# The causal mask of the diagonal block: a vector addition in PSUM instead of a masking product

## Chip, core and metric

The program runs on one core of a Trainium2 chip. The metric is device time in microseconds for one execution, and each kernel is judged by the median of several runs. "The profiled execution" is one further run, recorded by the hardware profiler; all rows shown are of it.

## What is computed

One layer of a decoder trunk for a prompt of 1024 tokens and for 8 samples of 8 tokens. The part that the change touches is the prompt's attention with forget gates, 8 heads of 64 channels, in fp32:

```python
# decay: d = cumsum(log sigmoid(z_f + b_f)) along the tokens, one row for each head
s = jnp.einsum('bqhd,bkhd->bhqk', q, k).astype(jnp.float32) * (HEAD_DIM ** -0.5)
s = s + jnp.transpose(dq, (0, 2, 1))[..., None] - jnp.transpose(dk, (0, 2, 1))[:, :, None, :]
mask = k_pos[None, :] <= q_pos[:, None]
s = jnp.where(mask, s, -jnp.inf)
p = jax.nn.softmax(s, axis=-1)
return jnp.einsum('bhqk,bkhd->bqhd', p.astype(v.dtype), v)
...
```

Around it stand the combined input projection, two other mixers, an output projection, a SwiGLU and two layer norms; later stages of the kernel run them, and the change leaves them as they are.

## The kernel before

Every engine has a program written out by hand, and engines wait for one another on counting semaphores. In the attention stage, which takes from about 121 to 418 us of the profile, the heads are taken two at a time, so there are four **quarters**, p = 0 to 3. Within a quarter there are eight **steps**, i = 0 to 7, one for each block of 128 queries. A step treats two **tiles**, r = 0 and 1, one for each head of the pair; n = 2i + r numbers the tiles of a quarter. A tile of step i has (i + 1) * 128 keys, since keys behind the query block are never computed; only the last 128 columns, the diagonal block, need a mask.

Each operand of a product is split in a high and a low part (`hi`, `lo`, type fp32r), and three products stand for one. In a step, in this order:

- TensorE, `scores(p, i)`: L1880 makes the logits of both tiles. The two heads lie on partitions 0 to 63 and 64 to 127, so that their products run side by side; tile 0 goes to the PSUM tensor psA, tile 1 to psB. Then L1883 adds the mask to the diagonal block by one product for each tile: identity (`identr`) times a matrix `maskr` with -1e30 above the diagonal. L1883 also tells VectorE that the tile is complete (`s_done`).
- VectorE, `scores_max(p, n)`: L1248 adds the decay row (`decay`, in SBUF, loaded by DMA for each tile and quarter) to the logits, writes the sum to `prob` in SBUF and takes the row maximum; L1250 negates it. Then the same for the second tile.
- ScalarE, `exp`: L866 takes the exponential of `prob`, and its row sum.
- VectorE, `normalise`: L1256 and L1257 divide each row by its sum, first tile 0, then tile 1.
- TensorE, `transposes(p, n)`: L1894 transposes the tile, in groups of four blocks, for each tile apart; ScalarE (L881, `pthi`) and VectorE (L1265, `ptlo`, in `pt_low`) copy them out in two parts, and `values(p, i)` (L1911 to L1913) multiplies them with v.

Between these pieces TensorE runs **fill**: pieces of the projection to q, k and v of the next quarter (L1826, L1829 and L1830; transposes of it at L1843 and L1845). VectorE has the matching pieces: L1222 and L1223 split q (`q_s`, `qlo`), L1232 and L1233 split k (`khi`, `klo`). The last quarter has no next one, and so no fill. GpSimd splits the weights (L619, L620) and v (L646, L647) and is otherwise idle here.

The order on TensorE in one step, as the loop has it: the transposes of tile 2i, a piece of fill, the transposes of tile 2i + 1, a piece of fill, `scores` of step i + 1, another piece of fill, `values` of step i. VectorE runs `pt_low` and a fill piece for each tile, and after the odd one `scores_max` of both tiles of step i + 1, `normalise` of both, and one more fill piece. Engines run their instructions in the order of the program. A call `link(x)` makes the engine wait until x is complete before it takes the next instruction; the semaphore is `dve_link` on VectorE. The decay row of tile r for the next quarter is loaded by ScalarE's queue once the old row was read for the last time (`mx_done`).

Of the kernel before, what the change touches and what calls it, by code (L numbers as in the profile page):

```python
# [22 lines left out]
F32 = mybir.dt.float32  # L23
F32R = mybir.dt.float32r
I32 = mybir.dt.int32
ALU = mybir.AluOpType
ACT = mybir.ActivationFunctionType

P = 128
# [70 lines left out]
def build(nc, a, out):  # L100
    with ExitStack() as ctx:
        def sem(name):
            return ctx.enter_context(nc.semaphore(name))
# [26 lines left out]
        identr = keep("identr", [P, P], F32R)  # L130
        maskr = keep("maskr", [P, P], F32R)
# [138 lines left out]
        GP = [psA, psB]  # L270
# [7 lines left out]
        def flat(ps):  # L278
            return ps[:, :, :].rearrange("p a b -> p (a b)")
# [26 lines left out]
        s = {n: sem(n) for n in names}  # L306
# [840 lines left out]
        def _(dve):  # L1147
            link = Links(dve, s["dve_link"])
            V = nc.vector
# [87 lines left out]
            def scores_max(p, n):  # L1237

                r, i = n % 2, n // 2
                w = (i + 1) * P  # L1240
                if n < 2:
                    dve.wait_ge(s[f"decay{r}_in"], p * 16 + 16)
                dve.wait_ge(s["s_done"], p * NTILE + (n + 1))
                if n >= 2:
                    dve.wait_ge(s["tr_done"], p * NG + (LAST_GROUP[n - 2] + 1))
                elif p:
                    dve.wait_ge(s["tr_done"], (p - 1) * NG + (LAST_GROUP[NTILE - 2 + n] + 1))
                link(V.tensor_tensor_reduce(prob[n % 2][:, 0:w], flat(GP[n % 2])[:, 0:w], decay[:, r, 0:w],  # L1248
                                            1.0, NEG, ALU.add, ALU.max, rowmax[:, n % 2:n % 2 + 1]))
                V.tensor_scalar(negmax[:, n % 2:n % 2 + 1], rowmax[:, n % 2:n % 2 + 1], -1.0, None,  # L1250
                                ALU.mult).then_inc(s["mx_done"], 1)
# [26 lines left out]
            for n in range(2):  # L1278
                scores_max(0, n)
            for n in range(2):  # L1280
                normalise(0, n)
            for p in range(HP):
                fill = qkv(p + 1) if p + 1 < HP else iter(())
                for n in range(NTILE):
                    pt_low(p, n)
                    next(fill, None)
                    if n % 2 == 0:
                        continue
                    ahead = (p, n + 1) if n + 1 < NTILE else (p + 1, 0)
                    for r in range(2 if ahead[0] < HP else 0):  # L1290
                        scores_max(ahead[0], ahead[1] + r)
                    for r in range(2 if ahead[0] < HP else 0):
                        normalise(ahead[0], ahead[1] + r)
                    next(fill, None)
# [98 lines left out]
            with dve.Fori(0, NT // 2) as half:  # L1393
                link.enter(half, 18)
                for e in range(2):
                    i = half * 2 + e
# [46 lines left out]
            for j, g in enumerate(POOL_ORDER):  # L1443
# [5 lines left out]
                x, xs = pb, ps0  # L1449
                for k, (y, ys) in enumerate(((w1, ps1), (w2, ps2), (w1, ps1), (w2, ps2))[:g + 1]):  # L1450
# [4 lines left out]
                    x, xs = y, ys  # L1455
# [246 lines left out]
        def _(pe):  # L1702
            mm, tr = nc.tensor.matmul, nc.tensor.transpose
# [31 lines left out]
            for k in range(KD):  # L1735
                m = tr(mi[0][:, k * NCOND:(k + 1) * NCOND], c9s[:, k * P:(k + 1) * P], ident[0:NCOND, 0:NCOND])
# [4 lines left out]
            for k in range(NT):  # L1741
                m = tr(psA[:, 0, k * DB * PST:(k + 1) * DB * PST], stok[:, k * P:(k + 1) * P], ident[0:DB * PST, 0:DB * PST])
            m.then_inc(s["setup_tr"], 1)
            for k in range(NT):
                m = tr(psA[:, 1, k * 2 * DB:(k + 1) * 2 * DB], ctok[:, k * P:(k + 1) * P], ident[0:2 * DB, 0:2 * DB])
            m.then_inc(s["setup_tr"], 1)
            pe.wait_ge(s["x_in"], 48)
            for g in range(18):
                if g >= 3:
                    pe.wait_ge(s["x_act" if (g - 3) % 2 else "x_dve"], (g - 3) // 2 + 1)  # L1750
                for j in range(4):
                    if g < 16:
                        m = tr(psB[:, g % 3, j * P:(j + 1) * P], xtok[:, 4 * (g % 2) + j, (g // 2) * P:(g // 2 + 1) * P], ident[:, :])
                    else:
                        k = 4 * (g - 16) + j
                        m = tr(psB[:, g % 3, j * NS:(j + 1) * NS], xtok[0:NS, QT, k * P:(k + 1) * P], ident[0:NS, 0:NS])
# [29 lines left out]
            for k in range(KD):  # L1786
                pe.wait_ge(s["hlo_done"], k + 1)
                for slot, ps, done in ((U_F, psB, "gemm_done"), (U_QKV, psA, "q_done")):
                    for c in range(3):
                        at, o = slice(c * CH, (c + 1) * CH), ps[:, c, 0:CH]  # L1790
                        m = mm(o, whi[slot][:, k, :], hhi[:, k, at], start=k == 0, stop=False)
# [3 lines left out]
                        m = mm(o, wlo[slot][:, k, :], hhi[:, k, at], start=False, stop=k == KD - 1)  # L1795
# [66 lines left out]
            def scores(p, i):  # L1862
                qhi, qlo, khi, klo = qk[p % 2]
                q = slice(i * P, (i + 1) * P)
                if i == 0:
                    pe.wait_ge(s["ql_done"], 3 * p + 3)
                    pe.wait_ge(s["kl_done"], p + 1)
                    if p:
                        pe.wait_ge(s["mx_done"], p * NTILE)
                    else:  # L1870
                        pe.wait_ge(s["tok_copied"], 6)
                else:
                    pe.wait_ge(s["mx_done"], p * NTILE + 2 * i)
                for c in range(0, (i + 1) * P, 512):
                    k = slice(c, min(c + 512, (i + 1) * P))
                    diag = k.stop == (i + 1) * P
                    for x, y in ((qhi, khi), (qhi, klo), (qlo, khi)):
                        for r in range(2):
                            rows = slice(HD * r, HD * r + HD)
                            mm(GP[r][:, c // 512, 0:k.stop - c], x[rows, q], y[rows, k],  # L1880
                               start=x is qhi and y is khi, stop=x is qlo and not diag)
                for r in range(2):
                    mm(GP[r][:, i * P // 512, i * P % 512:i * P % 512 + P], identr[:, :], maskr[:, :],  # L1883
                       start=False, stop=True).then_inc(s["s_done"], 1)

            def transposes(p, n):
                pe.wait_ge(s["pn_done"], p * NTILE + (n + 1))
# [35 lines left out]
            pe.wait_ge(s["lf_copied"], 2)  # L1923

            scores(0, 0)
            for p in range(HP):
                fill = qkv(p + 1) if p + 1 < HP else iter(())
                for n in range(NTILE):
                    transposes(p, n)
                    next(fill, None)  # L1930
                    if n % 2 and n + 1 < NTILE:
                        scores(p, n // 2 + 1)
                    elif n % 2 and p + 1 < HP:
                        scores(p + 1, 0)
                    if n % 2:
                        next(fill, None)
                        values(p, n // 2)
# [96 lines left out]
            for i in range(NT):  # L2034
                own, product = GP[i % 2], GP[(i + 1) % 2]
# [256 lines left out]
```

## Time and profile before

| | us |
|---|---|
| median of 3 runs | 2172.08 (2167.89 to 2176.71) |
| the profiled execution's own time | 2174.6 |
| its span, first to last instruction | 2173.0 |
| the attention stage in it, about | 297 |
| TensorE's mean granted clock over the span, as a share of 2.4 GHz | 0.972 |

The profile names engines PE (TensorE products), PEld (TensorE's weight loads), DVE (VectorE), ACT (ScalarE), POOL (GpSimd) and SP (the engine that issues most DMAs). L1248 is line 1248 of the kernel. In a row of the timeline stand the start and the length in us, then engine, line, operation, what it writes and reads, and the shapes; in brackets at the end the idle time of the engine ahead of the instruction, and what ended it. A row of several equal instructions has their number behind an x.

### The profile page before, as it was taken

The page shows a single profiled execution, that of the slowest core. Times are in us where ns is not written, and L with a number is a line of the kernel's source. Part 1 is how long each engine was busy: PE and PEld are TensorE (multiplying, and loading weights), DVE is VectorE, ACT ScalarE, POOL GpSimd, SP SyncE. Part 2 cuts the span into 40 slices and gives each one's busy share as a digit, 9 for nine tenths or more (in the row PEclk, how much of TensorE's full clock was granted, in tenths as well). Part 3 has the DMA queues.
Part 4 walks back from the last instruction along what each step waited for, and adds up shares of the span by engine and source line. Part 5 has one row for each costly group of instructions (what it writes and reads, how often), then busy time and mean ns, then how long its engine had stood idle before and what let it go on. Part 6 is the DMA issues. An engine that isn't in the chain of part 4 may idle for free.

```text
span 2173.0 us, 32999 instructions
## 1 busy us (share of the span) xinstructions
PE 2035.1 (94%) x13046; PEld 1931.0 (89%) x13046; DVE 790.9 (36%) x1423; ACT 389.1 (18%) x700; POOL 628.6 (29%) x482
## 2 busy tenths in 40 slices
PE   4988998788899999999999999999999999999996
PEld 3878887544599999999999998999999999999996
DVE  2445556533100032201712557234233423442226
ACT  1434445312110000000110134200000000000003
POOL 5031111132222222222332624423232323222223
PEclk9999999889999999999999999999999999999998
DMA  9232112267533112223111221111111111111112
GB/s 297 90 100 60 31 40 80 80 200 250 160 110 94 39 49 78 79 77 87 46 40 49 94 77 30 39 49 39 48 39 48 43 44 48 39 48 39 49 30 83
DMA packets 175721, 164.18 MB, mean 76 GB/s; under 512 B 15134, under 2 KB 139506, under 8 KB 175499
## 3 DMA queue, kind: packets, MB, share of 16 engines
q1 hardware_dynamic: 153307, 132.50, 20.0%
q0 software_dynamic: 6144, 17.01, 2.5%
q10 hardware_dynamic: 16184, 13.46, 2.1%
q8 instruction: 61, 1.00, 0.2%
q14 instruction: 25, 0.20, 0.0%
HBM read 149.03 MB, written 14.03 MB: 75 GB/s over the span
## 4 chain that ended last, share of the span: by engine, by line
PE 83%; DVE 6%; DMA 3%; SPq 3%; ACT 2%; issue 2%; POOL 1%; ACTq 0%; POOLq 0%; DVEq 0%
PE psA L1717 11%; PE psA L1721 10%; PE psA L1723 10%; PE psB L1723 10%; PE psB L1721 10%; PE psB L1717 10%; DMA kpage<-in_cache_k 2%; PE psB L1983 2%; PE psB L1826 2%; PE psB L1829 1%; PE psB L1830 1%; PE ps L1894 1%; PE psA L1880 1%; DVE prob L1248 1%; PE ps L1949 1%
## 5 line engine op out<-in xcount | busy, mean ns | idle before, releaser
L619 POOL CAST whi<-raw 128x1024 fp32r<-128x1024 f32 x131 | 136.0, 1038 | 1174.8 <-PE psA L1717 566.9
L620 POOL TENSOR_TENSOR wlo<-raw,whi 128x1024 fp32r<-128x1024 f32 x131 | 319.8, 2441 | 10.5
L1717 PE MATMUL psA<-hhi,whi 128*128 128x364 f32 x1008 | 222.7, 329 | 1.4 <-issue 1.4
L1721 PE MATMUL psA<-hlo,whi 128*128 128x364 f32 x1008 | 222.7, 329 | 0.0
L1723 PE MATMUL psA<-hhi,wlo 128*128 128x364 f32 x1008 | 222.7, 329 | 0.0
L1723 PE MATMUL psB<-hhi,wlo 128*128 128x364 f32 x960 | 212.0, 329 | 0.0
L1721 PE MATMUL psB<-hlo,whi 128*128 128x364 f32 x960 | 212.0, 329 | 0.0
L1717 PE MATMUL psB<-hhi,whi 128*128 128x364 f32 x960 | 211.2, 328 | 0.0
L1602 DVE TENSOR_TENSOR ft<-psB,sil 128x1092 f32<-128x1092 f32 x22 | 28.5, 1295 | 406.0 <-PE psB L1723 399.6
L1717 PEld LDWEIGHTS psA<-hhi,whi 128*128 128x128 f32 x1008 | 174.2, 188 | 2.1 <-issue 1.7
L1723 PEld LDWEIGHTS psA<-hhi,wlo 128*128 128x128 f32 x1008 | 175.3, 188 | 0.0
L1721 PEld LDWEIGHTS psA<-hlo,whi 128*128 128x128 f32 x1008 | 174.9, 188 | 0.0
L1723 PEld LDWEIGHTS psB<-hhi,wlo 128*128 128x128 f32 x960 | 167.0, 188 | 0.0
L1717 PEld LDWEIGHTS psB<-hhi,whi 128*128 128x128 f32 x960 | 166.4, 188 | 0.1
L1721 PEld LDWEIGHTS psB<-hlo,whi 128*128 128x128 f32 x960 | 166.5, 188 | 0.0
L1114 ACT CAST ahi<-ft 128x1092 fp32r<-128x1092 f32 x22 | 24.3, 1106 | 464.3 <-PE psB L1723 312.5
L1826 PE MATMUL psB<-hhi,whi 128*128 128x364 f32 x216 | 76.3, 353 | 7.1 <-DVE qlo L1223 4.8
L1717 PE MATMUL psB<-ahi,whi 128*128 128x364 f32 x369 | 81.5, 329 | 1.2 <-DVE alo L1471 1.2
L1723 PE MATMUL psB<-ahi,wlo 128*128 128x364 f32 x369 | 81.5, 329 | 0.0
L1721 PE MATMUL psB<-alo,whi 128*128 128x364 f32 x369 | 81.4, 329 | 0.0
L1717 PE MATMUL psA<-ahi,whi 128*128 128x364 f32 x363 | 81.1, 332 | 0.0
L1723 PE MATMUL psA<-ahi,wlo 128*128 128x364 f32 x363 | 80.0, 328 | 0.0
(418 smaller groups left out, 3647.0 us busy)
## 6 DMA issues: line engine op xcount, KB each, us to landing
raw<-in_w_in SPq DMA_DIRECT2D x53, 512.0 KB, 4.0
raw<-in_w_gate_up SPq DMA_DIRECT2D x44, 512.0 KB, 3.8
kpage<-in_cache_k SPq DMA_DIRECT2D x64, 256.0 KB, 4.1
vpage<-in_cache_v POOLq DMA_DIRECT2D x64, 256.0 KB, 4.0
ada_late<-in_ada_w SPq DMA_DIRECT2D x8, 2048.0 KB, 8.1
raw<-in_w_down SPq DMA_DIRECT2D x22, 512.0 KB, 3.8
ada<-in_ada_w SPq DMA_DIRECT2D x4, 2048.0 KB, 17.2
x_keep<-xt SPq DMA_DIRECT2D x1, 4368.0 KB, 13.8
```

The source lines that it names most:

```text
L619: link(nc.gpsimd.tensor_copy(whi[slot][:, 0:n, :], raw[slot][:, 0:n, :]))
L620: nc.gpsimd.tensor_tensor(wlo[slot][:, 0:n, :], raw[slot][:, 0:n, :], whi[slot][:, 0:n, :].bitcast(F32), ALU.subtract).then_inc(s["w_split ...
L1114: nc.scalar.copy(to, ft[k][:, :]).then_inc(s["fhi_done"], 1)
L1248: link(V.tensor_tensor_reduce(prob[n % 2][:, 0:w], flat(GP[n % 2])[:, 0:w], decay[:, r, 0:w], 1.0, NEG, ALU.add, ALU.max, rowmax[:, n % 2: ...
L1602: V.tensor_tensor(c3(ft[k][:, :]), cols(psB), c3(sil[k][:, :]), ALU.mult).then_inc(s["ft_done"], 1)
L1717: m = mm(ps[:, c, 0:CH], whi[slot][:, b, :], hi[:, k, c * CH:(c + 1) * CH], start=first, stop=False)
L1721: mm(ps[:, c, 0:CH], whi[slot][:, b, :], lo[:, k, c * CH:(c + 1) * CH], start=False, stop=False)
L1723: m = mm(ps[:, c, 0:CH], wlo[slot][:, b, :], hi[:, k, c * CH:(c + 1) * CH], start=False, stop=last)
L1826: m = mm(bank[:, 0:CH], whi[slot][:, k, :], hhi[:, k, at], start=k == 0, stop=False)
L1829: mm(bank[:, 0:CH], whi[slot][:, k, :], hlo[:, k, at], start=False, stop=False)
L1830: m = mm(bank[:, 0:CH], wlo[slot][:, k, :], hhi[:, k, at], start=False, stop=k == KD - 1)
L1983: m = mm(psB[rows, 2, :], ptrs[:, g, rows], vpage[:, half * hpg + g, :], start=g == 0, stop=half == 0 and g == hpg - 1)
```

## The change

The two masking products of each step go. The last of the score products of the diagonal block (`qlo` with `khi`) now closes the sum in PSUM and tells VectorE that the tile is complete. VectorE gets one more instruction for each tile: it adds `maskr`, which lies in SBUF, to the diagonal block in PSUM, in place, and waits for its end by `link` before it takes the row maximum.

```diff
@@ scores_max, on VectorE
                     dve.wait_ge(s["tr_done"], p * NG + (LAST_GROUP[n - 2] + 1))
                 elif p:
                     dve.wait_ge(s["tr_done"], (p - 1) * NG + (LAST_GROUP[NTILE - 2 + n] + 1))
+                own = GP[n % 2][:, i * P // 512, i * P % 512:i * P % 512 + P]
+                link(V.tensor_tensor(own, own, maskr[:, :].bitcast(F32), ALU.add))
                 link(V.tensor_tensor_reduce(prob[n % 2][:, 0:w], flat(GP[n % 2])[:, 0:w], decay[:, r, 0:w],
                                             1.0, NEG, ALU.add, ALU.max, rowmax[:, n % 2:n % 2 + 1]))
@@ scores, on TensorE
-                            mm(GP[r][:, c // 512, 0:k.stop - c], x[rows, q], y[rows, k],
-                               start=x is qhi and y is khi, stop=x is qlo and not diag)
-                for r in range(2):
-                    mm(GP[r][:, i * P // 512, i * P % 512:i * P % 512 + P], identr[:, :], maskr[:, :],
-                       start=False, stop=True).then_inc(s["s_done"], 1)
+                            m = mm(GP[r][:, c // 512, 0:k.stop - c], x[rows, q], y[rows, k],
+                                   start=x is qhi and y is khi, stop=x is qlo)
+                            if diag and x is qlo:
+                                m.then_inc(s["s_done"], 1)
```

The instructions of TensorE around the scores of step 2 in the second quarter, before. The numbers behind names tell buffers of one name apart:

```order
L1880 MATMUL psA<-klo_120,qhi_117 128x384
L1880 MATMUL psB<-klo_120,qhi_117 128x384
L1880 MATMUL psA<-khi_119,qlo_118 128x384
L1880 MATMUL psB<-khi_119,qlo_118 128x384
L1883 MATMUL psA<-maskr,identr 128x128
L1883 MATMUL psB<-maskr,identr 128x128
L1826 MATMUL psB<-hhi,whi_53 128x364
```

In the changed kernel the two rows of L1883 are gone, and the fill of the last row follows the scores directly; nothing else moves on TensorE.

VectorE at the same step, before, with what each instruction waits for. The rows `ISA` are the addition with row maximum (L1248), and the read of its accumulator:

```order
L1248 ISA prob_127,stat<-psA,decay 128x384 [waits tr_done,s_done]
L1248 ISA stat 128x1
L1250 TENSOR_SCALAR stat<-stat 128x1 [waits dve_link]
L1248 ISA prob_128,stat<-psB,decay 128x384 [waits tr_done,s_done]
L1248 ISA stat 128x1
L1250 TENSOR_SCALAR stat<-stat 128x1 [waits dve_link]
L1256 RECIPROCAL stat<-stat 128x1 [waits p_done]
L1257 TENSOR_SCALAR prob_127<-prob_127,stat 128x384 [waits dve_link]
```

And in the changed kernel, whose lines behind the insertion are two higher:

```order
L1249 TENSOR_TENSOR psA<-psA,maskr 128x128 [waits tr_done,s_done]
L1250 ISA prob_127,stat<-psA,decay 128x384 [waits dve_link]
L1250 ISA stat 128x1
L1252 TENSOR_SCALAR stat<-stat 128x1 [waits dve_link]
L1249 TENSOR_TENSOR psB<-psB,maskr 128x128 [waits tr_done,s_done]
L1250 ISA prob_128,stat<-psB,decay 128x384 [waits dve_link]
L1250 ISA stat 128x1
L1252 TENSOR_SCALAR stat<-stat 128x1 [waits dve_link]
L1258 RECIPROCAL stat<-stat 128x1 [waits p_done]
L1259 TENSOR_SCALAR prob_127<-prob_127,stat 128x384 [waits dve_link]
```

Each of the two row maxima now has an addition ahead of it, which takes over the wait for `s_done`, and the maximum waits for the addition; both additions stand ahead of the first reciprocal.

## Rows read from the trace of the kernel before

**Rows 1.** Windows, second and last quarter: stretch, its us, busy time by engine, TensorE clock, DMA.
```profile
199.80:278.20 78.40, 72.08 (x504) 66.01 (x502) 41.38 (x112) 34.81 (x88) 13.65 (x8) 1.00 0.17 49
...
356.50:418.20 61.70, 47.96 (x295) 39.66 (x293) 38.56 (x106) 29.03 (x75) 3.38 (x2) 0.81 0.10 35
```

**Rows 2.** Source view of L1883: shortest, median, longest ns; who waited, us, times.
```profile
L1883 PE MATMUL psA<-maskr,identr x32: 326/327/473, 116.7 to 404.6; 128*128 128x128 f32 x32
...
  DVE prob L1248: 47.2, 24
```

**Rows 3.** Timeline of TensorE, second quarter, step 2: scores' end, mask, fill.
```profile
217.81 0.33 PE L1880 MATMUL psA<-khi,qlo 64*128 64x384 f32 x1
...
218.07 0.33 PE L1883 MATMUL psA<-maskr,identr 128*128 128x128 f32 x1
...
218.35 0.38 PE L1826 MATMUL psB<-hhi,whi 128*128 128x364 f32 x1
...
222.08 0.41 PE L1826 MATMUL psB<-hhi,whi 128*128 128x364 f32 x1 [0.49 <-DVE qlo L1223]
```

**Rows 4.** Timeline of VectorE, the same step.
```profile
218.43 0.56 DVE L1248 CUSTOM_DVE_ANT_0 prob<-psA,decay 128x384 f32<-128x384 f32 x1 [2.99 <-PE psA L1883]
...
219.03 0.15 DVE L1250 TENSOR_SCALAR stat<-stat 128x1 f32<-128x1 f32 x1
219.15 0.56 DVE L1248 CUSTOM_DVE_ANT_0 prob<-psB,decay 128x384 f32<-128x384 f32 x1
...
219.96 0.16 DVE L1256 RECIPROCAL stat<-stat 128x1 f32<-128x1 f32 x1
220.16 0.42 DVE L1257 TENSOR_SCALAR prob<-prob,stat 128x384 f32<-128x384 f32 x1
...
221.47 0.47 DVE L1223 SCALAR_TENSOR_TENSOR qlo<-psB,qhi 128x296 fp32r<-128x296 f32 x1
```

**Rows 5.** Groups of VectorE by shape, attention stage: busy us, mean ns | idle us before.
```profile
L1265 DVE TENSOR_TENSOR ptlo<-ps,pthi 128x128 fp32r<-128x128 f32 x16 | 4.5, 284 | 12.5 <-ACT pthi L881 12.5
...
L1248 DVE CUSTOM_DVE_ANT_0 prob<-psA,decay 128x256 f32<-128x256 f32 x4 | 1.7, 414 | 0.0
...
L1222 DVE TENSOR_SCALAR q_s<-psB 128x64 f32<-128x64 f32 x3 | 0.7, 218 | 0.0
```

**Rows 6.** Timeline of TensorE, second quarter: transposes of steps 4 and 5 that waited.
```profile
244.37 0.74 PE L1894 MATMUL ps<-ident,prob 128*128 128x128 f32 x5 [2.07 <-DVE ptlo L1265]
...
250.21 0.66 PE L1894 MATMUL ps<-ident,prob 128*128 128x128 f32 x4 [1.16 <-DVE prob L1257]
```

**Rows 7.** Timeline of VectorE, second quarter, step 4: last normalise to the copy out.
```profile
240.98 0.55 DVE L1257 TENSOR_SCALAR prob<-prob,stat 128x640 f32<-128x640 f32 x1
241.45 0.69 DVE L1232 CAST khi<-kv 128x1024 fp32r<-128x1024 f32 x1
242.17 1.22 DVE L1233 TENSOR_TENSOR klo<-kv,khi 128x1024 fp32r<-128x1024 f32 x1
...
243.54 0.88 DVE L1265 TENSOR_TENSOR ptlo<-ps,pthi 128x512 fp32r<-128x512 f32 x2
```

**Rows 8.** Timeline of VectorE, second quarter, step 6: normalise of tile 0.
```profile
260.98 0.69 DVE L1257 TENSOR_SCALAR prob<-prob,stat 128x896 f32<-128x896 f32 x1
```

**Rows 9.** Timeline of TensorE, second quarter, step 6: transposes of tile 0.
```profile
262.39 0.49 PE L1894 MATMUL ps<-ident,prob 128*128 128x128 f32 x3
```

**Rows 10.** Timeline of VectorE, last quarter, step 0, tile 1.
```profile
359.20 0.29 DVE L1248 CUSTOM_DVE_ANT_0 prob<-psB,decay 128x128 f32<-128x128 f32 x1 [1.22 <-DMA decay<-nd_p]
```

**Rows 11.** Timeline of TensorE, last quarter: transposes of tile 0, steps 4 and 7.
```profile
381.24 0.55 PE L1894 MATMUL ps<-ident,prob 128*128 128x128 f32 x3 [1.13 <-DVE prob L1257]
...
408.72 0.55 PE L1894 MATMUL ps<-ident,prob 128*128 128x128 f32 x3 [1.12 <-DVE prob L1257]
```

**Rows 12.** Windows as in rows 1: clock after the first quarter's start, and in the last.
```profile
127.40:366.30 238.90, 217.19 (x1514) 197.75 (x1513) 127.50 (x346) 106.53 (x269) 43.12 (x25) 1.00 0.19 55
366.40:376.50 10.10, 9.15 (x37) 7.14 (x38) 6.84 (x23) 4.99 (x15) 0.00 (x0) 0.50 0.01 2
```

## The prediction

> **What bounds the kernel now.** I read the windows by quarter first. TensorE is busy for 72.1 of 78.4 us in the second quarter, at full clock, and for 48.0 of 61.7 us in the last, where the clock averages 0.81; VectorE is busy for about half of the second quarter and for 38.6 us of the last [rows 1]. So while there is fill, TensorE's own work sets most of the time, and in the last quarter, without fill, the chain from scores over maximum, exponential and division to the transposes does. Averages hide which steps are which, so I then went through the timeline of TensorE for its waits, and at each wait through VectorE's timeline to see what was late. The reader is to look in each row for the bracket at its end: a bracket with DVE on TensorE means that VectorE's time counts there.
>
> **What is removed.** 32 pairs of masking products. A single one is recorded with a median of 0.327 us [rows 2], but products overlap, and what a pair takes from TensorE is the distance from its first start to the start of the work behind it: 218.07 to 218.35, that is 0.28 us [rows 3]. Where TensorE has no wait in a step, that is the gain; 32 of them would be 9.0 us. Part of it may be no gain, since the first product over all 128 rows behind products over 64 rows starts late in any case (0.26 us behind them [rows 3]); fill has to make that turn now, and I assume that it costs the same.
>
> The signal to VectorE also comes earlier. Before, the maximum started at 218.43 [rows 4], 0.035 us behind the end of the first masking product (218.07 + 0.327 = 218.40) [rows 2, 3]. Now the addition can start 0.035 us behind the end of the last score product, 217.81 + 0.33 = 218.14, so at 218.18: 0.25 us earlier.
>
> **What is added.** 64 additions on VectorE, 128x128, one operand in PSUM and one in SBUF. The nearest row is L1265 in that shape, with the same kinds of input: 284 ns [rows 5]. It writes to SBUF, and no row of before has VectorE writing to PSUM, so the price is bounded: below by 218 ns for an operation from PSUM on half the columns, above by 414 ns for the addition with maximum on twice the columns [rows 5]. I take 284 ns. The wait for its end comes on top: behind a linked reciprocal, which ends at 219.96 + 0.16 = 220.12, the next instruction starts at 220.16, some 0.035 us later, whereas the second maximum starts 0.03 us ahead of the end of the negation, for which it does not wait (219.03 + 0.15 against 219.15) [rows 4]. So each addition lengthens VectorE's chain by 0.284 + 0.035 = 0.32 us. Both additions of a step stand ahead of the first division, so tile 0 waits for both too: 0.64 us. Less the 0.25 us of the earlier signal, **all that hangs on a division comes 0.39 us later**, counted from the scores (bounds: 2 * 0.253 - 0.25 = 0.26 and 2 * 0.449 - 0.25 = 0.65).
>
> The trace prices the wait for one's own end at some 0.06 us against no wait [rows 4]. The Trainium skill (VectorE: DVE Perf Modes, The DRAIN you can't avoid) says that a semaphore behind each VectorE operation costs nothing extra; by that, the lag would be nearer 0.26 us than 0.39 and the sum below about 2 us smaller. The same page's rules tell kernel authors to minimise the number of VectorE operations, which speaks against this change. The Trainium skill (Advanced Engine Details and Errata, The Read-Write Bubble) calls VectorE closer to SBUF than to PSUM, by which an addition into PSUM would lie above 284 ns; no row here shows that.
>
> **Where the lag is covered, and where it isn't**, in the second quarter:
> - Steps 6, 7 and 0: covered. In step 6 the division of tile 0 ends at 260.98 + 0.69 = 261.67 [rows 8], and the transposes start at 262.39 behind other products, without a wait [rows 9]. That is 0.72 us of slack. TensorE comes 0.28 earlier and the division 0.39 later, which needs 0.67: just enough. Gain 0.28 each. The cover is `values` and the fill; were it gone, these steps too would lose 0.39.
> - Step 2: not covered. Behind both divisions, in VectorE's order, stands the fill piece `qlo`, which starts at 221.47 [rows 4] and for whose end TensorE already waits 0.49 us at 222.08 [rows 3]. Loss 0.39; what TensorE saved becomes a longer wait.
> - Step 4: not covered. The split of k follows the last division directly (division 240.98 + 0.55 = 241.53, split at 241.45, copy out at 243.54) [rows 7], and TensorE waits 2.07 us for that copy [rows 6]. Loss 0.39.
> - Step 5: not covered. The transposes wait 1.16 us for the division itself [rows 6]. Loss 0.39.
> - Steps 1 and 3 lie between; each may go from a gain of 0.28 to a loss of 0.64 (step 1's maximum starts behind a fill piece and not behind the signal, so there the earlier signal is worth nothing). I take nothing for them together.
>
> So a quarter with fill comes to 3 * 0.39 - 3 * 0.28 = **+0.33 us**. In the first, step 0 is hidden behind the splitting of weights and gains nothing: **+0.61**. In the third, step 7 hands over to the last quarter, so I count it below: **+0.61**.
>
> **Handover and last quarter.** The maximum of tile 1 of the last quarter's first step waits for the load of its decay row [rows 10], which is issued when the third quarter's last maximum is done. That maximum is 0.39 later, and the addition behind the load adds 0.32: **+0.7**. From there nothing covers the divisions: TensorE waits for them from 1.13 us in step 4 to 1.12 in step 7 [rows 11]. Seven steps at 0.39: **+2.7**.
>
> The sum is 0.33 + 0.61 + 0.61 + 0.7 + 2.7 = **+5 us**. The profiled execution took 2174.6 us, so about 2179.6 for its like; the median of the runs lies 2.5 us below it, and I put the forecast on the median: 2172.1 + 5 = **2177 us**. Behind the attention stage everything starts with its end, so the shift should pass through unchanged.
>
> With the low bound of the addition (17 lags of 0.26, a smaller handover, 7 gains of 0.28, steps 1 and 3 gaining) the sum is about +1 us; with the high one (17 lags of 0.65, steps 6 and 7 no longer gaining, steps 1 and 3 losing) about +12.5. A difference under 0.5% (10.9 us) is about what a measurement of this kernel can't tell from none: three runs of before already span 8.8 us. So the likeliest outcome is a slight loss that reads as no change.
>
> **Rivals.**
> - *TensorE gets its time back everywhere.* If additions cost little beyond the earlier signal, each step gains up to 0.28: at best 2172 - 9 = 2163 us. For it speaks that TensorE is the busiest engine [rows 1]. Against it, TensorE's waits for VectorE in steps 2, 4 and 5 [rows 3, 6] and throughout the last quarter [rows 11] don't shrink by work taken from TensorE.
> - *Writing to PSUM is dear.* At 414 ns or more for an addition the covered steps lose their cover as well: about 2185 us, and higher above that. It turns a reading of "no change" into a loss from about 390 ns on. Nothing in the trace prices it.
> - *The clock falls in a quarter with fill.* From 127.4 to 366.3 us it was granted in full, 2.4 GHz; for 366.4 to 376.5, the last quarter's start, it was halved to 1.2 GHz [rows 12], just when fill had ended and TensorE began to wait. The change lengthens the waits of steps 4 and 5 from 2.07 and 1.16 [rows 6] by 0.67 each. If that brings the lower level once in each of the three quarters, a stretch like the one in the last quarter, with TensorE busy for 9.15 of 10.1 us, costs at most half of the busy time, 4.6 us: up to 14 on top of 5, about 2191 us. Against it: in the quarters with fill the level held through such waits. This is my rival on the slow side; it decides as soon as two quarters are hit.
>
> **Chances.** Forecast, between +1 and +9: 0.66. TensorE's time comes back (-9 to +1): 0.12. Additions into PSUM near or above the high bound: 0.10. The clock: 0.12. For the range I leave out the far half of the first rival and most of the clock's: 2169 to 2185; the forecast's own range is 2173 to 2181. Faster by over 0.5% would need more than the best gain, 0.03; slower by over 0.5% takes most of the clock case and over half of the dear additions, 0.17; within 0.5%, 0.80.
>
> **What would show it.** In the changed profile the additions should have a mean near 284 ns, at 64 instructions, with the maximum some 0.035 us behind each. The score products' end and the first addition should lie 0.04 us apart. TensorE's waits in the second quarter should read near 1.1 us in step 2, 2.7 in step 4 and 1.8 in step 5, none or hardly any in steps 6 and 7; the last quarter's near 1.7 us. The quarters with fill should each be within 1 us of 78.4, the last about 3 us longer. I am wrong if additions are far from 284 ns, if the waits of steps 2, 4 and 5 don't grow, if step 6 and 7 begin to wait, or if the clock in the first three quarters isn't 1.00.

## The result and the profile after

The changed kernel takes 2181.35 us in the median of 7 runs (2178.14 to 2186.68), the kernel before 2172.08; the ratio is 1.0041, with a 95% interval of 1.0025 to 1.0057. Measured again, in 9 runs on another occasion, it is 1.0033 (1.0022 to 1.0044), with the kernel before at 2174.65 there. So it is slower by 7 to 9 us: inside the stated range of 2169 to 2185 us, at the upper end of the forecast's own +1 to +9, and under the 0.5% that I had set for telling it from no change. The profiled execution went from a span of 2173.0 to 2179.7 us.

First the price of the added instruction. The source view of the additions to psA (shortest, median, longest in ns, then the first and last start); those to psB have the same median:

```profile
L1249 DVE TENSOR_TENSOR psA<-psA,maskr x32: 289/299/300, 117.1 to 411.7; 128x128 f32<-128x128 f32 x32
```

299 ns, against the 284 that I took from L1265 [rows 5]. Then step 2 of the second quarter, which answers to [rows 3] and [rows 4]; TensorE first, the end of the scores, the fill, and the fill that waits for `qlo`:

```profile
218.36 0.33 PE L1882 MATMUL psA<-khi,qlo 64*128 64x384 f32 x1
...
218.62 0.43 PE L1828 MATMUL psB<-hhi,whi 128*128 128x364 f32 x1
...
223.00 0.41 PE L1828 MATMUL psB<-hhi,whi 128*128 128x364 f32 x1 [1.05 <-DVE qlo L1223]
```

VectorE at the same step:

```profile
218.73 0.30 DVE L1249 TENSOR_TENSOR psA<-psA,maskr 128x128 f32<-128x128 f32 x1 [2.73 <-PE psB L1882]
219.06 0.56 DVE L1250 CUSTOM_DVE_ANT_0 prob<-psA,decay 128x384 f32<-128x384 f32 x1
...
219.66 0.15 DVE L1252 TENSOR_SCALAR stat<-stat 128x1 f32<-128x1 f32 x1
219.74 0.30 DVE L1249 TENSOR_TENSOR psB<-psB,maskr 128x128 f32<-128x128 f32 x1
220.07 0.56 DVE L1250 CUSTOM_DVE_ANT_0 prob<-psB,decay 128x384 f32<-128x384 f32 x1
...
222.39 0.47 DVE L1223 SCALAR_TENSOR_TENSOR qlo<-psB,qhi 128x296 fp32r<-128x296 f32 x1
```

The fill now follows the last scores by 0.26 us, and not by 0.54: TensorE did get 0.28 us back. The addition starts 0.04 us behind the scores (218.36 + 0.33 = 218.69), and each maximum 0.03 to 0.04 behind its addition. But `qlo` starts 222.39 - 218.36 = 4.03 us behind the last scores' start, before 221.47 - 217.81 = 3.66, and so TensorE waits 1.05 us instead of 0.49: what it saved went into the wait, and the step became 0.37 us longer.

The other places of the second quarter where TensorE waits, to be held against [rows 6], and two that are new or longer:

```profile
201.21 0.30 PE L1847 MATMUL psB<-ident,kv 128*64 128x128 f32 x1 [0.25 <-ACT tok L806]
...
245.45 0.41 PE L1895 MATMUL ps<-ident,prob 128*128 128x128 f32 x2 [2.50 <-DVE ptlo L1267]
...
251.58 0.33 PE L1895 MATMUL ps<-ident,prob 128*128 128x128 f32 x1 [1.71 <-DVE prob L1259]
...
277.95 0.30 PE L1895 MATMUL ps<-ident,prob 128*128 128x128 f32 x1 [1.02 <-DVE ptlo L1267]
```

Steps 4 and 5 went from 2.07 and 1.16 to 2.50 and 1.71. Step 0 has a wait for ScalarE that the kernel before didn't have, and step 7's second transposes wait 1.02 us (0.75 before).

By quarter (the stretch, its us, busy time by engine, the clock; cut where the first score product of a quarter starts, and at the end where TensorE's first transposes of the next stage start; the second to the last quarter):

```profile
200.42:279.48 79.06, 70.23 (x487) 64.06 (x486) 45.06 (x128) 34.39 (x88) 13.64 (x8) 1.00 0.17 48
279.48:359.45 79.97, 71.71 (x487) 65.32 (x486) 45.07 (x128) 34.38 (x88) 13.65 (x8) 0.98 0.15 42
359.45:426.28 66.83, 48.52 (x278) 39.22 (x277) 42.60 (x123) 29.63 (x78) 3.38 (x2) 0.77 0.09 32
```

Cut in the same way, the kernel before takes 78.34, 78.34 and 62.52 us. The second quarter, at full clock in both, is 0.72 us longer; the third 1.63, at a clock of 0.98 where it was 1.00; the last 4.31, at 0.77 where it was 0.81 [rows 1].

### The profile page after: what moved, and what is told of

The parts are those of the page before. It is cut to its first block, busy times and chain, and to the rows that moved or that the text cites. A ratio compares the mean times of both kernels' runs of the same rounds, so it can differ in the third digit from the quotient of the medians.

```text
span 2179.7 us, 32935 instructions
## 1 busy us (share of the span) xinstructions
PE 2030.6 (93%) x12982; PEld 1925.7 (88%) x12982; DVE 806.2 (37%) x1487; ACT 388.1 (18%) x700; POOL 628.4 (29%) x482
## 4 chain that ended last, share of the span: by engine, by line
PE 84%; DVE 6%; SPq 2%; ACT 2%; DMA 2%; issue 2%; POOL 1%; ACTq 0%; POOLq 0%; DVEq 0%
PE psA L1719 11%; PE psA L1723 10%; PE psA L1725 10%; PE psB L1725 10%; PE psB L1723 10%; PE psB L1719 10%; PE psB L1828 2%; PE psB L1984 2%; PE psB L1832 1%; PE psB L1831 1%; PE psA L1882 1%; PE ps L1895 1%; DVE prob L1250 1%; PE ps L1950 1%; DMA kpage<-in_cache_k 1%
```

## Experiments

Each time is compared with runs of the kernel before on the same chip. Since TensorE's clock turned out to matter, a second number stands with each: the time that TensorE spent at 1.2 GHz, worked out as 2 * (1 - mean granted clock) * span for each run, and averaged. For the kernel before it is 116 us over the 66 runs beside these experiments, for the changed kernel 124 (7 runs) and 129 (9 runs).

**Neither product nor addition.** The changed kernel without its additions; the mask of the diagonal blocks is left out.

```diff
-                own = GP[n % 2][:, i * P // 512, i * P % 512:i * P % 512 + P]
-                link(V.tensor_tensor(own, own, maskr[:, :].bitcast(F32), ALU.add))
```

> Neither masking products nor additions: the causal mask of the diagonal blocks is left out, so these blocks attend to later tokens too. It isolates what is removed from TensorE and the earlier signal. Theory A (the loss of the change is the additions' lag in steps that nothing covers): the 17 steps that hang on a division gain the earlier signal, 0.25 us each, and 5 covered ones 0.28 each, steps 1 and 3 a little: 6 to 8 us below the kernel before, 2164 to 2166 us, and so about 15 us below the changed kernel; TensorE's wait in step 4 of the second quarter falls back from 2.50 to about 2.1 us, in step 5 from 1.71 to about 1.2. Rival B (most of the loss is TensorE's clock, and the additions are mostly hidden): no more than 3 us below the changed kernel's time without its low-clock stretches, so 2172 to 2176 us, and waits as in the changed kernel.

Measured: 2167.5 us, ratio 0.9975 (0.9962 to 0.9989), 118 us at the lower clock. That is 5.4 us below the kernel before, a little less than theory A had, and some 14 below the changed kernel. So rival B falls: what the change removes is worth 5 us, and what it adds costs nearly three times as much, a part of it by the clock (see below). The waits of steps 4 and 5 read 2.02 and 0.94 us in the second quarter, the second behind a stretch at the lower clock.

**Both product and addition.** The kernel before with the additions on top; the mask then counts twice.

```diff
                 elif p:
                     dve.wait_ge(s["tr_done"], (p - 1) * NG + (LAST_GROUP[NTILE - 2 + n] + 1))
+                own = GP[n % 2][:, i * P // 512, i * P % 512:i * P % 512 + P]
+                link(V.tensor_tensor(own, own, maskr[:, :].bitcast(F32), ALU.add))
```

> Masking products as before, and the additions as well (the mask counts twice, which changes nothing that is allowed). It isolates the additions without the earlier signal and without time given back to TensorE. Theory A: each uncovered division comes 2 * (0.30 + 0.035) = 0.67 us later, 17 times, 11.4 us; the covered steps have 0.7 us of slack and lose little: 11 to 14 us above the kernel before, 2183 to 2187 us. In the second quarter the waits of steps 2, 4 and 5 grow by about 0.65 us each over the kernel before (0.49, 2.07, 1.16). Rival B (additions hidden): within 4 us of the kernel before. Rival C (each step pays for its additions, covered or not): 32 * 0.67 = 21 us above, 2193 us.

Measured: 2190.38 us, ratio 1.0074 (1.0055 to 1.0092), so 16 us (12 to 20) above: more than the 11 to 14 of theory A, though the interval reaches into them, less than theory C, far from B. The steps tell which: 2 is 0.63 us longer, 3 and 6 only 0.05 and 0.01, and 7 is 0.33 longer. Covered steps do hide their additions. The rest beyond 11 us fits the clock: 129 us at the lower level are 13 more than before, and in this profile steps 4 and 5 of each quarter with fill, where the clock fell, take 1.4 to 1.6 us more than two lags of 0.63. The waits of steps 2, 4 and 5 read 1.05, 2.50 and 1.71 us, as in the changed kernel, and not 0.65 above those of before.

**Masking products ahead of the scores, in TensorE's waits.** The kernel before; in steps 5 and 6 of each quarter, step 0 of the later ones and 1 to 7 of the last, the mask is written first and the scores are added to it.

```diff
...
+            def mask(p, i):
+                pe.wait_ge(s["mx_done"], p * NTILE + 2 * i)
+                w = i * P % 512
+                for r in range(2):
+                    mm(GP[r][:, i * P // 512, w:w + P], identr[:, :], maskr[:, :], start=True, stop=False)
+                    if w:
+                        mm(GP[r][:, i * P // 512, 0:w], identr[:, :], maskr[:, 0:1].to_broadcast([P, w]), start=False, stop=False)
...
                 for n in range(NTILE):
+                    ahead = (p, n // 2 + 1) if n // 2 + 1 < QT else (p + 1, 0)
+                    if n % 2 == (0 if p == HP - 1 or ahead[1] == 6 else 1) and ahead[0] < HP and early_mask(*ahead):
+                        mask(*ahead)
                     transposes(p, n)
```

> The kernel before, without additions; the masking products of some steps are issued earlier, into time in which TensorE waits anyway, and the scores are added on top of them: steps 5 and 6 of every quarter, step 0 of the later quarters and steps 1 to 7 of the last. Where the diagonal chunk is wider than 128 columns, a product of identity with zeros fills the rest. Theory A: the signal to VectorE comes 0.25 us earlier in step 5 of three quarters and in six steps of the last, and TensorE gains 0.28 in step 6 of three quarters: 3 us below the kernel before, 2168 to 2170 us, and some 11 us below the changed kernel. Rival D (TensorE's work counts, wherever it stands): the same or slower than before by up to 3 us, for the added products.

Measured: 2166.48 us, ratio 0.9977 (0.9961 to 0.9993). So rival D falls here. The kernel gained 5 us where 3 were expected, and mostly not for the reason given: its time at the lower clock is 101 us, some 15 less than before, and in its last quarter the clock averages 0.97 where the kernel before had 0.81 [rows 1]:

```profile
357.76:413.40 55.64, 42.11 (x305) 34.21 (x304) 38.38 (x107) 29.52 (x78) 3.38 (x2) 0.97 0.12 41
```

Step 6 of the quarters with fill got 0.22 of the 0.28 us that theory A gave it. But step 3 of the last quarter, for one, is 1.25 us shorter, far more than an earlier signal can bring. The products stand in time in which TensorE would wait, and that gave the next theory, F: part of every difference here is clock.

**Half of each addition.** The changed kernel with additions of 64 columns; half of the diagonal blocks stays unmasked.

```diff
-                own = GP[n % 2][:, i * P // 512, i * P % 512:i * P % 512 + P]
-                link(V.tensor_tensor(own, own, maskr[:, :].bitcast(F32), ALU.add))
+                own = GP[n % 2][:, i * P // 512, i * P % 512:i * P % 512 + P // 2]
+                link(V.tensor_tensor(own, own, maskr[:, 0:P // 2].bitcast(F32), ALU.add))
```

> The changed kernel with additions of 64 columns instead of 128: the right half of each diagonal block stays unmasked. Theory A: an addition falls from 299 to about 230 ns, so each of 17 lags shrinks by 0.14 us: 2.3 us below the changed kernel, 5 to 7 us above the kernel before, 2177 to 2179 us. Rival E (an addition into PSUM costs the same whatever its size): 299 ns as before, and no difference to the changed kernel (9 us above the kernel before, 2181 us).

Measured: 2177.31 us, ratio 1.0020 (1.0006 to 1.0033), 118 us at the lower clock. The addition takes

```profile
L1249 DVE TENSOR_TENSOR psA<-psA,maskr x32: 222/233/233, 114.2 to 407.3; 128x64 f32<-128x64 f32 x32
```

so 66 ns less, twice a step, and steps 2, 4 and 5 are 0.14 to 0.15 us shorter than in the changed kernel. Rival E falls. At 4 us above the kernel before, the time lies a little under the 5 to 7 expected.

**Additions into SBUF.** The result goes to an unused tile; the mask is left out of the results. This kernel ran once.

```diff
-                link(V.tensor_tensor(own, own, maskr[:, :].bitcast(F32), ALU.add))
+                link(V.tensor_tensor(identr[:, :], own, maskr[:, :].bitcast(F32), ALU.add))
```

> The changed kernel, but each addition writes its result to an unused SBUF tile and not back to PSUM: the mask is left out of the results. It prices the write into PSUM. Theory A: 284 ns as in the row of the same shape before the change, against 299 ns into PSUM; so 15 of 299 ns are the price of the place, and the lag in steps 2, 4 and 5 shrinks by 0.03 us, too little to see in the time. Rival H (the write into PSUM also lengthens the way to the next instruction): the maximum starts less than 0.03 us behind the addition instead of 0.035 to 0.04.

```profile
L1249 DVE TENSOR_TENSOR identr<-psA,maskr x32: 279/292/293, 117.0 to 409.6; 128x128 fp32r<-128x128 f32 x32
```

292 ns, so the write into PSUM costs 7 ns, and half of the 15 that I was short lies elsewhere. The maximum follows the addition by 0.03 us as before; rival H is not seen. The time of the one run was 2178.17 us.

**Unused products in the last quarter**, with the changed kernel and with the kernel before: four products of 256 columns at each of 11 places where TensorE waits for transposes.

```diff
                 for n in range(NTILE):
+                    if p == HP - 1 and n >= 2 and (n % 2 == 0 or n >= 8):
+                        pe.wait_ge(*qkv_emptied(p, 14))
+                        for _ in range(4):
+                            mm(psB[:, 2, 0:256], identr[:, :], hhi[:, 0, 0:256], start=True, stop=True)
                     transposes(p, n)
```

> The changed kernel with 44 products of 256 columns added on TensorE in the last quarter, four at each of 11 places where it waits for transposes; their results are not used. No signal moves. Theory F (beyond the additions' lag, the change costs time at TensorE's lower clock, because TensorE waits longer in the last quarter; keeping it busy there gives that back): the time at 1.2 GHz, worked out from the granted clock, falls from about 124 us to 105 to 115, and the time by 0.36 us for each: 3 to 7 us below the changed kernel, 2175 to 2179 us, 1.001 to 1.003 of the kernel before; the lags of steps 2, 4 and 5 in the quarters with fill stay at +0.37. Rival G (the low stretches don't depend on what TensorE does in these waits): the clock as in the changed kernel, and 2182 to 2185 us.

> The kernel before with the same 44 products in the last quarter. Theory F: the masking products that were issued earlier gained mostly by what they did to the clock, and not by the earlier signal; so the time at 1.2 GHz falls from about 114 us to 100 or so and the kernel gains 3 to 6 us without any other change: 2167 to 2170 us. Rival D (the gain of the earlier masking products was the earlier signal): within 1 us of the kernel before, or slower.

Measured: with the changed kernel 2179.1 us, ratio 1.0018 (1.0003 to 1.0033), 108 us at the lower clock; with the kernel before 2167.4 us, ratio 0.9972 (0.9961 to 0.9984), 94 us. Rivals G and D fall: 44 products whose results nobody reads make the kernel before 6 us faster, though no signal moved. The changed kernel gains 3 to 5 us by them. The last quarter, first of the changed kernel with them, then of the kernel before with them:

```profile
364.42:426.08 61.66, 46.35 (x322) 38.63 (x321) 43.23 (x123) 29.50 (x78) 3.40 (x2) 0.92 0.12 39
```

```profile
357.55:413.30 55.75, 44.15 (x338) 37.22 (x337) 38.50 (x107) 29.41 (x78) 3.39 (x2) 1.00 0.11 39
```

The clock column is what to read: 0.92 where the changed kernel had 0.77, and 1.00 where the kernel before had 0.81; TensorE does more and the quarter is shorter. In the first, the lags of steps 2 and 4 in quarters at full clock stand at +0.36 to +0.37, as without the products.

**Everything that helped, on the kernel before:** the earlier masking products, the 44 products, and 13 more at steps 4 and 5 of each quarter with fill, which alone are shown here.

```diff
...
+                    elif n in (9, 10):
+                        pe.wait_ge(s["mx_done"], p * NTILE + n // 2 * 2 + 2)
+                        for _ in range(8 if n == 9 else 5):
+                            mm(psA[:, 0, 0:256], identr[:, :], hhi[:, 0, 0:256], start=True, stop=True)
```

> The kernel before with the earlier masking products (steps 5 and 6 of every quarter, step 0 of the later ones, steps 1 to 7 of the last), the 44 unused products of the last quarter, and 13 more in the waits of steps 4 and 5 of each quarter with fill. Theory F: the low stretch near step 5 of the quarters with fill goes as well; time at 1.2 GHz 85 to 95 us in all, against 115 before and 94 with the 44 products alone; with 1 us from the earlier signal the time is 8 to 11 us below the kernel before, 2162 to 2165 us, ratio 0.995 to 0.9965. Rival D: one or the other was enough, and there is nothing left to add: the ratio of the 44 products alone, 0.997, or worse, since products issued in a wait may delay the work behind it.

**The changed kernel again.** No edit.

> The changed kernel as it is, once more and in more runs, for its time at 1.2 GHz and its time beside the kernel before on the same chip. Theory A with F: 1.004 of the kernel before (0.0025 for the lags, 0.0015 for the clock), time at 1.2 GHz 120 to 126 us against 115. Rival I (the first measurement overstated it; lags alone): 1.0025, and 115 us at 1.2 GHz.

Measured: the first 2165.36 us, ratio 0.9953 (0.9940 to 0.9966), 91 us at the lower clock: 10 us faster than the kernel before, and the best of all here, so rival D falls for it too. Its second quarter is at full clock and takes 77.85 us; steps 5 and 6 there are 0.28 and 0.21 shorter, the earlier signal and TensorE's time. The second 2182.01 us, ratio 1.0033 (1.0022 to 1.0044), with 129 us at the lower clock, so rival I falls on the clock, and the ratio lies between the two.

## Why the prediction held, step by step

**The mechanism of the lag held.** The length of each step of the second quarter, from the start of the first score product to that of the next step in the timelines (difference to the kernel before, in us; "low" where the clock fell in that step, so that it can't be compared):

| step | 0 | 1 | 2 | 3 | 4 | 5 | 6 | 7 |
|---|---|---|---|---|---|---|---|---|
| before | 8.13 | 9.36 | 9.24 | 9.65 | 9.23 | 11.03 | 11.56 | 10.14 |
| forecast | -0.28 | 0 | +0.39 | 0 | +0.39 | +0.39 | -0.28 | -0.28 |
| changed kernel | 0 | 0 | +0.37 | -0.21 | +0.37 | +0.36 | -0.22 | +0.06 |
| no product, no addition | 0 | 0 | -0.27 | -0.21 | low | low | -0.23 | -0.21 |
| both | 0 | 0 | +0.63 | +0.05 | low | low | +0.01 | +0.33 |
| half an addition | 0 | +0.02 | +0.22 | -0.21 | +0.23 | +0.22 | -0.21 | -0.07 |

The uncovered steps 2, 4 and 5 behave as the sum of two additions less the earlier signal: +0.63 with the additions alone, -0.27 with the earlier signal alone, +0.37 with both. With 299 ns instead of 284 the sum for a lag would be 2 * (0.299 + 0.035) - 0.25 = +0.42, so the term is right to 0.05 us either way. Most of these 0.05 us are in the rows of VectorE above: the second addition starts 0.07 us ahead of the end of the negation (219.66 + 0.15 = 219.81), where the second maximum started 0.03 us ahead [rows 4].

**Cover in steps 0 and 7 was mis-sized.** I counted on -0.28 in each and looked only at the transposes of the first tile. In step 7 these did come earlier; but the second tile's transposes wait for `ptlo`, for 0.75 us before the change already, which I had not looked at. `ptlo` waits for `pthi` on ScalarE, whose order is second exponential, copy of v, copy of the output, `pthi`. The second exponential is late by the lag. Before, the copy of the output still waited for TensorE:

```profile
274.65 0.54 ACT L888 COPY oraw<-psA 64x128 f32<-64x128 f32 x2 [0.21 <-PE psA L1913]
```

In the changed kernel this slack is gone, and the rows of ScalarE show all queued behind the exponential without a break:

```profile
275.59 0.44 ACT L800 COPY kv<-psB 128x364 f32<-128x364 f32 x1
275.93 0.54 ACT L888 COPY oraw<-psA 64x128 f32<-64x128 f32 x2
276.50 1.07 ACT L881 CAST pthi<-ps 128x512 fp32r<-128x512 f32 x2
```

In step 0 TensorE's saved time became the wait for `tok` (L806, 0.25 us) shown above. It is there without the additions too, so this saving on TensorE can't shorten step 0. Steps 1 and 3, taken at nothing together, gave 0 and -0.21. The quarter came to +0.73 instead of +0.33.

**The handover's path was wrong.** I had +0.7 for the load of the decay row, and +0.39 for step 1 behind it. VectorE waited for the load only 0.31 us, and not 1.22 [rows 10]:

```profile
361.53 0.30 DVE L1249 TENSOR_TENSOR psB<-psB,maskr 128x128 f32<-128x128 f32 x1 [0.31 <-DMA decay<-nd_p]
```

From its issue to its landing this load of tile 1 took 6.7 us, where I had taken the 7.6 us of before as fixed; in the other profiles it is 6.4 to 7.5 us with additions and 7.1 to 7.6 without, and why stays open. Step 0 became 0.24 us shorter. But neither that nor the load sets the time. In step 1 TensorE's products with v (`values` of step 0) wait for GpSimd, which splits v. The trace of before shows this wait already, and the prediction left it out; first before, then after the change:

```profile
364.22 0.36 PE L1911 MATMUL psA<-pthi,vhi 128*128 128x256 f32 x1 [2.18 <-POOL vlo L647]
```

```profile
367.14 0.55 PE L1912 MATMUL psA<-pthi,vhi 128*128 128x256 f32 x1 [2.81 <-POOL vlo L647]
```

They start 7.68 and 7.69 us behind the first score product of the quarter, and in ten of the eleven profiles, with additions and without, 7.68 to 7.72 us behind it. So what step 0 gains or loses is hidden there, and the forecast followed a chain that didn't end last. Steps 0 and 1 together took 0.64 us more, where I had +1.1. The clock has a part in that: it fell at 366.67 us here, ahead of these products, and in the kernel before at 366.35, 9.8 us into the quarter. Without mask and addition, where it fell in step 1 too, the two steps are 0.22 us longer. How the 0.64 us divide between the clock and the lag of step 1 is not shown.

**The last quarter** was forecast at +2.7 behind its step 0 and shows +4.55 in this execution, with the clock at 0.77, and +2.1 in the profile of the repeated run, with the clock at 0.84. At full clock it can be compared where both kernels have the unused products: steps 3, 4 and 5 take 5.66, 7.50 and 8.07 us with the addition and 5.21, 7.19 and 7.67 with the masking products, so +0.45, +0.31 and +0.40 about the forecast +0.39. The waits for the division grew as far as forecast, to 1.71 us in step 7, against 1.12 in [rows 11].

**The clock was the term that the sum lacked.** I had it as a rival, at up to 14 us if it fell near steps 4 and 5 in each quarter with fill. It does fall there, in the third quarter of this execution:

```profile
325.80:329.00 3.20, 3.20 (x18) 2.70 (x19) 1.96 (x4) 0.63 (x2) 0.00 (x0) 0.50 0.00 0
```

That made step 5 longer by 1.26 us and not by 0.36, so it cost 0.9 us. In the profile of the repeated run the clock falls there in all three quarters with fill, at a cost of 2.0, 1.5 and 0.6 us. So the mechanism exists, at 4 us together where I had 14, and two quarters hit don't yet decide the case: that run took 2177.71 us. And it isn't the change's alone: the kernel without mask and addition shows the same level at its steps 4 and 5 (243.6 to 246.8 us), and so does the kernel before with the unused products of the last quarter (244.3 to 247.5). Over the 150 or so runs of nine kernels, one straight line with a level of its own for each kernel gives 0.33 us of time for 1 us at the lower clock; this is a correlation. By that line the changed kernel, at the 116 us of the kernel before, would take 3 to 6 us more than it (the two measurements apart), which brackets the +5 of the sum; its 8 to 14 us more at the lower level cost 3 to 5 us, which is the rest of the measured 7 to 9. That more work of TensorE in the waits raises the clock of the last quarter is shown by the unused products. That the longer waits of the changed kernel are what raised its time at the lower level fits, also with both mask and addition (129 us) and half an addition (118), but no run isolates it, and the kernel without either has 118 us although its waits of steps 4 and 5 are shorter than before.

**Signs of being wrong.** Of those that I had named, the additions near 284 ns and the longer waits of steps 2, 4 and 5 came out near the forecast. Two others did show: the second transposes of step 7 wait longer, and the clock in the third quarter isn't 1.00, which makes that quarter 1.63 us longer where I had allowed 1. Both belong to terms treated above, the cover and the clock.

**Rivals.** TensorE's time doesn't come back everywhere, since the steps that wait get nothing. Writing to PSUM isn't dear (7 ns). The forecast of "no change by 0.5%" was right in sign and verdict, with 5 us where 7 to 9 were measured. That the sum came so near is in part luck: the missing gains of steps 0 and 7 and the clock, which it put at nothing, made it too small, and the handover made it too large.

## What to carry to other kernels

Before work is moved from the busiest engine to an idler one, go through the steps in order and ask of each who waits at its end: here 0.28 us of TensorE's work went from every step; two of eight kept most of it, and three others paid 0.37 us for the longer chain on VectorE. Cover must be checked along every engine's queue that hangs on the late result, and not only at the first wait: ScalarE's queue used up the cover in step 7. Before a chain is priced, look further down for a wait that ends later: GpSimd's split of v hid what happened in the last quarter's first step. And where TensorE waits often in a stretch, read its granted clock in the windows before crediting or blaming an edit: here, by the straight line over all runs, the clock took 3 to 5 of the 7 to 9 us.

## What the runs showed of the hardware

- Products whose results are not used made the kernel before 6 us faster; in its profile the granted clock of the last quarter rose from 0.81 to 1.00.
- VectorE adding 128x128 fp32 in place in PSUM took 299 ns, 292 with the result in SBUF, and 233 in place with 64 columns.
- An instruction of VectorE that waits for the one ahead started 0.03 to 0.04 us behind its end, where one that doesn't wait for it started 0.03 to 0.08 us ahead of that end.
